# Final norm: sums with the frames on the partitions, the inverse spread by products with the identity, squares added by GpSimd

## The edit

GpSimd, not VectorE or TensorE, now adds the squares of all three chunks. The sum over features is a product whose weights are the 128x128 squares of one tile of frames and whose moving operand is one column of ones, so that the sums stand with a frame on each partition: 128 x 4, 3 or 2 numbers a chunk, on which the root and the reciprocal are taken. A product of the inverse, broadcast over 128 columns as weights, with the identity spreads it over the partitions into a PSUM bank. VectorE multiplies `x`, gain and that bank in one instruction, for all blocks; ScalarE's multiplication by the gain goes, and GpSimd scales nothing any more. The sums of chunks 0 and 1 now follow steps 9 and 17 on TensorE (10 and 18 before), the spreads steps 10 and 18. The last square of chunk 2 is added by the product, in PSUM.

```diff
-SUMS_AFTER, SCALE_AFTER = (2, 2), (3, 3)
-SCALED_AFTER = {12: (0, 4, 5), 13: (0, 5, 6), 17: (0, 6, 7), 18: (0, 7, 8),
-                20: (1, 0, 2), 21: (1, 2, 4), 22: (1, 4, 6), 23: (1, 6, 8)}
+SUMS_AFTER, SPREAD_AFTER = {9: 0, 17: 1}, {10: 0, 18: 1}
+SPREAD_PLACE = (7, 6, 7)
+SCALED_AFTER = {11: (0, 0, 2), 12: (0, 2, 4), 13: (0, 4, 6), 14: (0, 6, 8),
+                19: (1, 0, 2), 20: (1, 2, 4), 21: (1, 4, 6), 22: (1, 6, 8)}
...
-        y_rstd = r("y_rstd", [P, T])
+        y_root = r("y_root", [P, 4])
+        y_inverse = r("y_inverse", [P, 4])
...
         # GpSimd
-            for c in range(len(LAST_AT)):
-                pool.wait_ge(y_scaled, c + 1)
-                for m in final_blocks(c, "pool"):
-                    pool.wait_ge(y_gained, KB * c + m + 1)
-                    pool.tensor_tensor(x[:, m, last_frames(c)], x[:, m, last_frames(c)], y_rstd[:, last_frames(c)],
-                                       ALU.mult).then_inc(y_ready["pool"], 1)
+            for q in range(N_LAST - 1):
+                c, m = q // KB, q % KB
+                total = y_sumsq[:, last_frames(c)]
+                if m:
+                    pool.wait_ge(y_squared, q + 1)
+                    if m > 1:
+                        pool.wait_ge(y_summed, q)
+                    pool.tensor_tensor(total, square_of(q - 1) if m == 1 else total, square_of(q),
+                                       ALU.add).then_inc(y_summed, 2 if m == 1 else 1)
...
         # ScalarE
+                n = LAST_WIDTHS[c] // P
                 act.wait_ge(y_sums, c + 1)
-                act.activation(y_rstd[:, last_frames(c)], bank[LAST_BANKS[7 if c < 2 else 6]][:, 0:LAST_WIDTHS[c]], ACT.Sqrt, bias=eps[:],
+                act.activation(y_root[:, 0:n], spread_bank(c)[:, 0:n], ACT.Sqrt, bias=eps[:],
                                scale=1.0 / D).then_inc(y_roots, 1)
...
-                act.activation(x[:, m, last_frames(c)], x[:, m, last_frames(c)], ACT.Copy,
-                               scale=const("g_final", m)).then_inc(y_gained, 1)
...
         # VectorE
-            def final_sum(q):
-                ...
-                dve.reciprocal(y_rstd[:, last_frames(c)], y_rstd[:, last_frames(c)]).then_inc(y_scaled, 1)
+                dve.reciprocal(y_inverse[:, 0:n], y_root[:, 0:n]).then_inc(y_inverted, 1)
...
-                    dve.tensor_tensor(x[:, m, last_frames(c)], x[:, m, last_frames(c)], y_rstd[:, last_frames(c)],
-                                      ALU.mult).then_inc(y_ready["dve"], 1)
+                    dve.scalar_tensor_tensor(x[:, m, last_frames(c)], x[:, m, last_frames(c)], const("g_final", m),
+                                             spread_bank(c)[:, 0:LAST_WIDTHS[c]], ALU.mult, ALU.mult).then_inc(y_ready, 1)
...
         # TensorE
-                pe.matmul(bank[LAST_BANKS[7]][:, 0:LAST_WIDTHS[c]], ones[:], y_sumsq[:, last_frames(c)], start=True,
-                          stop=True).then_inc(y_sums, 1)
-            def add_square(q):
-                ...
+                pe.wait_ge(y_summed, min(KB * (c + 1), N_LAST - 1))
+                ...
+                for t in range(LAST_WIDTHS[c] // P):
+                    at = LAST_AT[c] + P * t
+                    whole = c < len(LAST_AT) - 1
+                    mm = pe.matmul(spread_bank(c)[:, t:t + 1], y_sumsq[:, at:at + P], ones[:, 0:1], start=True, stop=whole)
+                    if not whole:
+                        pe.wait_ge(y_squared, N_LAST)
+                        mm = pe.matmul(spread_bank(c)[:, t:t + 1], square_of(N_LAST - 1)[:, tile(t)], ones[:, 0:1],
+                                       start=False, stop=True)
+                mm.then_inc(y_sums, 1)
+            def spread(c):
+                pe.wait_ge(y_inverted, c + 1)
+                for t in range(LAST_WIDTHS[c] // P):
+                    mm = pe.matmul(spread_bank(c)[:, tile(t)], y_inverse[:, t:t + 1].to_broadcast([P, P]), ident[:],
+                                   start=True, stop=True)
+                mm.then_inc(y_spread, 1)
```

More of the change, by code:

```diff
@@ L174 @@
 LAST_PLACE = (0, 1, 2, 3, 4, 5, 6, 7) + (0, 1, 2, 3, 4, 5, 6, 0) + (1, 2, 3, 4, 5, 0, 1, 2)
-SUMS_AFTER, SCALE_AFTER = (2, 2), (3, 3)
-SCALED_AFTER = {12: (0, 4, 5), 13: (0, 5, 6), 17: (0, 6, 7), 18: (0, 7, 8),
-                20: (1, 0, 2), 21: (1, 2, 4), 22: (1, 4, 6), 23: (1, 6, 8)}
+SUMS_AFTER, SPREAD_AFTER = {9: 0, 17: 1}, {10: 0, 18: 1}
+SPREAD_PLACE = (7, 6, 7)
+SCALED_AFTER = {11: (0, 0, 2), 12: (0, 2, 4), 13: (0, 4, 6), 14: (0, 6, 8),
+                19: (1, 0, 2), 20: (1, 2, 4), 21: (1, 4, 6), 22: (1, 6, 8)}
 Q_LAST = 2 * KB
+Y_STORES = [(0, 0, 4), (0, 4, 8), (1, 0, 4), (1, 4, 8), (2, 0, 4), (2, 4, 6), (2, 6, 7), (2, 7, 8)]
 def last_bank(q):
@@ L599, in build @@
                              "s_split", "d_done", "d_evac"))
-        y_squared, y_gained, y_summed, y_sums, y_roots, y_scaled = (
-            sem(n) for n in ("y_squared", "y_gained", "y_summed", "y_sums", "y_roots", "y_scaled"))
-        y_added = sem("y_added")
+        y_squared, y_summed, y_sums, y_roots, y_inverted, y_spread, y_ready = (
+            sem(n) for n in ("y_squared", "y_summed", "y_sums", "y_roots", "y_inverted", "y_spread", "y_ready"))
         w_last_rounded = sem("w_last_rounded")
-        y_ready = {"pool": sem("y_ready_pool"), "dve": sem("y_ready_dve")}
         stored_conv, stored_y = sem("stored_conv"), sem("stored_y")
@@ L622, in last_frames, with square_of, spread_bank @@
             return slice(LAST_AT[c], LAST_AT[c] + LAST_WIDTHS[c])
-        def final_blocks(c, eng):
-            by_pool = 4 if c == 0 else 0
-            return range(by_pool) if eng == "pool" else range(by_pool, KB)
+        def square_of(q):
+            c = q // KB
+            if c < len(LAST_AT) - 1:
+                return y_square[:, q % 2, 0:LAST_WIDTHS[c]]
+            at = LAST_WIDTHS[c] * (q // 2 % 2)
+            return y_square[:, q % 2, at:at + LAST_WIDTHS[c]]
+        def spread_bank(c):
+            return bank[LAST_BANKS[SPREAD_PLACE[c]]]
         def conv_tap(blk, tap):
@@ L856, in _ @@
             n_stores = 0
-            for c in range(len(LAST_AT)):
[L858 to L867, removed]
+            for c, first, last in Y_STORES:
+                sp.wait_ge(y_ready, KB * c + last)
+                sp.dma_start(io["o_y"][:, first:last, last_frames(c)],
+                             x[:, first:last, last_frames(c)]).then_inc(stored_y, 16)
+                n_stores += 1
             for stored, n in ((stored_mkv, 1), (stored_skv, 8), (stored_ckv, 1), (stored_state, 1), (stored_s0, 1),
@@ L1382, in final_root @@
             def final_root(c):
+                n = LAST_WIDTHS[c] // P
                 act.wait_ge(y_sums, c + 1)
-                act.activation(y_rstd[:, last_frames(c)], bank[LAST_BANKS[7 if c < 2 else 6]][:, 0:LAST_WIDTHS[c]], ACT.Sqrt, bias=eps[:],
+                if c:
+                    act.wait_ge(y_inverted, c)
+                act.activation(y_root[:, 0:n], spread_bank(c)[:, 0:n], ACT.Sqrt, bias=eps[:],
                                scale=1.0 / D).then_inc(y_roots, 1)
@@ L1389, in _ @@
                 act.wait_ge(d_evac, 3 * KB * (NGRP - 2) + q + 1)
[L1390 to L1395, removed]
-                act.activation(x[:, m, last_frames(c)], x[:, m, last_frames(c)], ACT.Copy,
-                               scale=const("g_final", m)).then_inc(y_gained, 1)
-                if c and m == SUMS_AFTER[c - 1]:
-                    final_root(c - 1)
+                if q >= 2:
+                    act.wait_ge(y_summed, q - 1 if q < Q_LAST + 2 else max(q - 3, Q_LAST))
+                act.activation(square_of(q), x[:, m, last_frames(c)], ACT.Square).then_inc(y_squared, 1)
+                if q in SUMS_AFTER:
+                    final_root(SUMS_AFTER[q])
             final_root(len(LAST_AT) - 1)
@@ L1960, in _, with final_inverse @@
                 gate(2 * (NGRP - 1) + kb, last_hi[kb], last_lo[kb])
-            def final_sum(q):
[L1963 to L1973, removed]
+            def final_inverse(c):
+                n = LAST_WIDTHS[c] // P
                 dve.wait_ge(y_roots, c + 1)
-                dve.reciprocal(y_rstd[:, last_frames(c)], y_rstd[:, last_frames(c)]).then_inc(y_scaled, 1)
+                if c:
+                    dve.wait_ge(y_spread, c)
+                dve.reciprocal(y_inverse[:, 0:n], y_root[:, 0:n]).then_inc(y_inverted, 1)
             def scale_output(c, first, last):
-                dve.wait_ge(y_scaled, c + 1)
+                dve.wait_ge(y_spread, c + 1)
                 for m in range(first, last):
-                    dve.wait_ge(y_gained, KB * c + m + 1)
-                    dve.tensor_tensor(x[:, m, last_frames(c)], x[:, m, last_frames(c)], y_rstd[:, last_frames(c)],
-                                      ALU.mult).then_inc(y_ready["dve"], 1)
+                    dve.scalar_tensor_tensor(x[:, m, last_frames(c)], x[:, m, last_frames(c)], const("g_final", m),
```

(24 more changed lines are left out.)

## The program it belongs to

```python
def conv_ffn(x, conv_prev, g, w_up, w_conv, b_conv, w_down):
    ...
    return (jax.nn.silu(a) * b) @ w_down, ext[:, T:]

def trunk_layer(...):
    ...
    x = x + y                       # y: the down projection of conv_ffn
    return x, (...)

y_prompt = rmsnorm(xp, g_final)     # x * rsqrt(mean(x*x) + 1e-6) * g_final, over the 1024 features
y_sample = rmsnorm(xs, g_final)
```

## The kernel as it stood

| what | value |
|---|---|
| time, median of 3 runs | 1717.68 us (1717.11 to 1718.44) |
| the profiled execution: its time, its span | 1718.55 us, 1716.8 us |
| TensorE busy over the span | 98% |
| the chain that ended last, TensorE's share | 92% |
| granted clock of TensorE, mean | 0.998 |
| from 1660 us on: TensorE, VectorE, GpSimd busy in 1687 to 1697 us | 8.77, 10.00, 5.96 us |
| the same in 1697 to 1708 us | 10.87, 9.11, 0.00 us |
| the same in 1708 to 1717 us | 0.05, 4.52, 0.00 us |

### One profiled run, no edit

The page is one execution under the profiler, slowest core; times in us unless marked ns, Lnnn a source line. Parts: engine busy times, 40 slices in busy tenths (PEclk is TensorE's granted clock), DMA queues, the critical chain, the costliest instruction groups (busy, mean ns, idle before and its releaser), DMA issues.

```text
span 1716.8 us, 26435 instructions
## 1 busy us (share of the span) xinstructions
PE 1680.3 (98%) x10463; PEld 1554.9 (91%) x10463; DVE 1077.6 (63%) x1434; ACT 539.8 (31%) x959; POOL 495.1 (29%) x221
## 2 busy tenths in 40 slices
PE   7999999999999999999999999999999999999997
PEld 7999899766666789998999999999999999999997
DVE  7863466796666754537577556565655656565568
ACT  7210111486666542105232120211202021120235
POOL 1772122000000214430234333333433333343431
PEclk9999999999999999999999999999999999999999
DMA  5222111411122314316211111111111111111113
GB/s 217 86 75 80 53 39 37 135 36 62 62 98 68 112 55 134 131 38 264 89 38 37 50 37 49 37 43 43 37 49 37 49 37 49 37 39 47 37 47 111
DMA packets 35005, 119.28 MB, mean 69 GB/s; under 512 B 4976, under 2 KB 8016, under 8 KB 32496
## 3 DMA queue, kind: packets, MB, share of 16 engines
q1 hardware_dynamic: 32624, 108.76, 19.6%
q10 hardware_dynamic: 2304, 9.44, 1.6%
HBM read 100.73 MB, written 15.17 MB: 68 GB/s over the span
## 4 chain that ended last, share of the span: by engine, by line
PE 92%; DVE 3%; ACT 2%; issue 1%; POOL 0%; DMA 0%; DVEq 0%; SPq 0%; ACTq 0%
PE scores L2005 36%; PE bank L2005 34%; PE scores L2251 3%; PE bank L2308 3%; PE scores L2078 2%; PE bank L2332 2%; PE scores L2027 1%; PE bank L2014 1%; PE scores L2273 1%; PE bank L2362 1%; PE bank L2366 1%; PE bank L2325 1%; PE bank L2602 1%; DVE kbuf L1652 1%; PE bank L2027 0%
## 5 line engine op out<-in xcount | busy, mean ns | idle before, releaser
L880 POOL TENSOR_TENSOR w_hi<-w_raw,zero 128x1024 fp32r<-128x1024 f32 x96 | 188.7, 1965 | 1127.9 <-PE bank L2005 477.5
L2005 PE MATMUL scores<-act_hi,w_hi 128*128 128x384 f32 x960 | 323.9, 337 | 0.0
L2005 PE MATMUL scores<-act_lo,w_hi 128*128 128x384 f32 x960 | 322.6, 336 | 0.0
L2005 PE MATMUL scores<-act_hi,w_lo 128*128 128x384 f32 x960 | 322.6, 336 | 0.0
L883 POOL TENSOR_TENSOR w_lo<-w_raw,w_hi 128x1024 fp32r<-128x1024 f32 x96 | 252.0, 2625 | 7.5
L1933 DVE TENSOR_TENSOR x<-bank,x 128x384 f32<-128x384 f32 x216 | 120.4, 557 | 103.6 <-PE bank L2005 103.6
L2005 PEld LDWEIGHTS scores<-act_hi,w_hi 128*128 128x128 f32 x960 | 180.5, 188 | 0.4
L2005 PEld LDWEIGHTS scores<-act_lo,w_hi 128*128 128x128 f32 x960 | 180.5, 188 | 0.0
L2005 PEld LDWEIGHTS scores<-act_hi,w_lo 128*128 128x128 f32 x960 | 180.5, 188 | 0.0
L2005 PE MATMUL bank<-act_hi,w_hi 128*128 128x384 f32 x528 | 177.9, 337 | 0.0
L2005 PE MATMUL bank<-act_hi,w_lo 128*128 128x384 f32 x528 | 177.4, 336 | 0.0
(11 more groups left out here) (361 smaller groups left out, 3121.4 us busy)
## 6 DMA issues: line engine op xcount, KB each, us to landing
w_raw<-wstream SPq DMA_DIRECT2D x108, 512.0 KB, 3.6
x_blk<-xT ACTq DMA_DIRECT2D x8, 576.0 KB, 4.6
x_mid<-x_blk ACTq DMA_DIRECT2D x8, 576.0 KB, 3.1
x<-x_mid SPq DMA_DIRECT2D x4, 1152.0 KB, 5.3
z<-cache_k SPq DMA_DIRECT2D x4, 1024.0 KB, 5.3
z<-cache_v SPq DMA_DIRECT2D x4, 1024.0 KB, 7.3
mk_c<-mk_c SPq DMA_DIRECT2D x4, 1024.0 KB, 12.5
mv_c<-mv_c SPq DMA_DIRECT2D x4, 1024.0 KB, 14.5
```

The source lines that it names most:

```text
L880: pool.tensor_tensor(w_hi[:, k], w_raw[:, k], zero[:].unsqueeze(2).to_broadcast([P, KB, P]), ALU.add).then_inc(w_rounded, 1)
L2005: mm = pe.matmul(out, w[:, k, at + kb], x(kb), start=first and kb == 0 and n == 0, stop=last and kb == n_kb - 1 and n == 2)
```

## Expected

TensorE was taken to bound the kernel up to its last product, then a short chain; the last product 0.5 us earlier and 1.4 us less behind it gave 1.9 us less than 1717.7: 1715.8 us, range 1712.8 to 1718.4.

## Measured

Run time stayed within half a per cent, up by 0.24%.

The changed kernel takes 1721.63 us (median of 14 executions, 1721.02 to 1722.54) where the kernel before takes 1717.67 us on the same chip: a ratio of 1.0024, with a 95% interval of 1.0017 to 1.0031. It is slower by 4.0 us. The profiled execution has a span of 1720.7 us, against 1716.8 us.

A forecast was written before the change was run, and what follows sets the result against it.

The forecast's parts named there:

- What leaves TensorE's stream: Before TensorE's last product: five products with ones, sums of chunks 0 and 1, and a 1.2 us wait go, 5.2 us together.
- The sums and spreads that come in: On TensorE before its last product: two sums of narrow products and two spreads, priced by the old sums, 2.8 us together.
- The wait behind step 9: TensorE waits about 1.9 us at chunk 0's sum for seven GpSimd additions, which end near 1679.2 us.
- The duration of one addition: GpSimd's additions of chunk 0's squares: 1.25 us each, taken from 2.41 us for 1024 wide and 1.54 us for a 512-wide product.
- the time between the additions: GpSimd's seven additions for chunk 0: from near 1670.4 to near 1679.2 us at 1.25 us each, with no gaps counted.
- What the wait costs beyond itself: Behind the wait at chunk 0's sum: no further cost named; only about 1.9 us of waiting counted.
- The tail: Behind the last product: reciprocal (1.76 us) and wide root shrink to a few columns, a spread comes in; 1.4 us less.
- The eight scales: Behind the last product: the eight scales and the stores stay, with no change in time counted.
- the risk: GpSimd additions of 1.54 us or more, VectorE stretched too: TensorE waits 4 us at chunk 0, some at chunk 1; near 1719 us.
- the second chunk's sum: Sum of chunk 1 on TensorE: main forecast has GpSimd's work done in time; the adverse case has some waiting there.

## Review

### Why the prediction was wrong

**The main cause.** In the changed kernel TensorE, which bounds the kernel, stands idle for 3.8 us behind step 9 (the second feature block of the second chunk), until GpSimd has added the squares of the first chunk, and then its clock is granted at half (0.50) for nearly 7 us. With the sum of that chunk put three steps later, and nothing else changed but the steps that hang on it, the kernel took 1715.6 us in place of 1721.6: wait and clock together cost 6.0 us. With the wait filled by products that nothing reads, so that only the clock was kept up, it took 1719.2 us: the lower clock alone costs 2.4 us (3.0 us between the two profiled executions), the wait the rest.

**What leaves TensorE's stream, forecast 5.2 us.** Right: five products of 0.43 us, two sums of 0.86 and 0.91 us and the old wait of 1.2 us are gone.

**The sums and spreads that come in, forecast 2.8 us.** In the changed kernel they took 4.4 us (1.46 + 0.56 and 1.71 + 0.67). When the clock was kept up they took 3.2 us (1.05 + 0.56 and 0.89 + 0.67), so that 0.4 us of the miss lies in the price and 1.2 us in the clock.

**The wait behind step 9, forecast 1.9 us: the step that failed.** It was named, but came to 3.8 us. (The forecast's own terms, 1670.4 us and seven additions of 1.25 us against the end of step 9 at 1677.4 us, give 1.8 us.) The duration of one addition was nearly right (1.25 us taken, 1.29 measured), though the 2.41 us from which it was taken are those of a subtraction; what failed is that the time between the additions was put at nothing. Squares lie in two buffers, and the first addition reads both, so the third square starts only when the first addition has ended, and GpSimd idles 0.8 us ahead of the second. Every later addition waits for its own predecessor's result, 0.14 us each time, a pitch of 1.43 us; the squares are not what it waits for then, the fifth being done 0.85 us ahead of its addition. Seven additions took 10.5 us where 8.75 were forecast. They began at 1670.09 us in place of 1670.4, but TensorE had ended step 9 at 1676.8 in place of 1677.4, so that against TensorE they began 0.3 us late.

The Trainium skill, in "GPSIMD Engine Reference", section "Elementwise — side-by-side cycle accounting", gives a float32 addition of 2048 columns on GpSimd as 1.96 times as long as on VectorE. The traces come near it: the 512-wide addition took 1.29 us on GpSimd and, where VectorE added instead, 0.69 us, 1.87 times.

**What the wait costs beyond itself, forecast nothing.** This failed too. The forecast took a wait as lost time only, as the 1.2 us wait of the kernel before had been, with the clock at 1.00 behind it. Behind 3.8 us of idling, the first chunk's sums, step 10 and the first spread took 7.2 us where they take 4.2 us at the full clock. With the clock kept up the wait alone was left, and the kernel took 1719.2 us against 1717.9 us for the kernel before in the same runs: a ratio of 1.0008 (0.9999 to 1.0017), no loss clear of the noise.

The Trainium skill, in "TensorE: Matmul & The Clock Gate", section "What's actually happening", says that TensorE's clock has two levels, 1.2 and 2.4 GHz, set by how busy the engine has lately been. The traces agree: 1.00 ahead of the wait, 0.50 in the 4 us from 1682 us on, and 1.00 there when the wait was filled with products that nothing reads.

**The tail, forecast 1.4 us less.** Right in mechanism, too large: 0.7 us. From the start of the last addition to `x` to the first scale it took 3.06 us in place of 3.99 us: reciprocal and root fell from 1.76 and 0.48 us to 0.18 and 0.27, but sum (0.84 us) and spread (0.72 us) are two trips through TensorE where there was one of 0.71 us. The eight scales then took 3.22 us in place of 2.77, where the forecast had taken them as unchanged; each now multiplies twice and reads the inverse from PSUM, and no run shows which of the two costs the time. From the end of the last scale to the end of the span it took 3.4 us in place of 3.7.

**The way to the other side.** The prediction named GpSimd's additions as the risk, with a wait of 4 us and an end near 1719 us. The wait was 3.8 us, but not for the reason given, additions of 1.54 us or more: one addition took 1.29 us, and the time between them made up the rest, so that the 4 us came out near by luck. The 2.6 us by which the end at 1719 us fell short are about what the clock costs, which that case left out too. It held that VectorE would be stretched as well, and that did not happen: its additions to `x` took 0.69 us beside GpSimd's. Nor did TensorE wait at the second chunk's sum; there the main forecast was right.

### What to carry to other kernels

Before work is handed to a slower engine, count its whole chain up to the instruction that waits for it, with the buffers it shares and the handshake between two instructions (0.14 us here, ten per cent of the pitch), and place the consumer behind the end of that chain: three steps later turned a loss of 4.0 us into a gain of 2.3 us against the kernel before in the same runs. A wait on the engine that bounds the kernel has two prices, the idle time and the clock behind it; 1.3 us of idling (with VectorE adding the squares of the first chunk) left the clock at 1.00 here, 3.8 us cost 2.4 to 3.0 us more.

### What the runs showed of the hardware that was not expected

At this wait the clock did not fall while TensorE idled, but after it had gone back to work: it was 1.00 in the 3.80 us of the wait, 0.68 in the 1.4 us behind it and 0.50 in the next 5.5 us, with TensorE busy all the time. Being back at work is no condition for it: at the end of the kernel before, TensorE had run nothing since 1708.1 us, and the clock was 0.50 from 1713 us to the end of the span. What paid at this wait was the work behind it.

With the sum of the first chunk one step later than in the changed kernel, TensorE idled 1.8 us ahead of it, and one and the same kernel came out in two groups, 1717.4 to 1717.9 us with a mean clock of 0.998 and 1719.5 to 1720.7 us with 0.995 to 0.997, so that a median over executions can hide two groups some 2 us apart. Only an execution of the first group has a trace, and there the clock held; that it fell in the second is not shown.

GpSimd's additions and VectorE's additions to `x` from PSUM hardly stretched each other (1.29 and 0.69 us, against 1.27 and 0.68 us with the other engine idle), while in the kernel before VectorE's 512-wide products of two operands in SBUF took 1.78 us beside GpSimd and 0.67 us without it.
